# Two decoder layers written out in the program instead of looped over, and the modulation weights dealt 2, 1, 2, 1 over the input projection

**Profiler page.** How to read it: one execution, slowest core, us unless ns; L and a number is a source line. 1 busy time by engine, 2 the same in 40 slices (tenths; PEclk the granted TensorE clock), 3 DMA queues, 4 the chain that set the end, 5 groups by cost and what they waited for, 6 DMA issues and landing times.

```text
span 1736.6 us, 29088 instructions
## 1 busy us (share of the span) xinstructions
PE 1642.3 (95%) x11856; PEld 1202.7 (69%) x11856; DVE 574.5 (33%) x1109; ACT 379.4 (22%) x715; POOL 19.4 (1%) x26
## 2 busy tenths in 40 slices
PE   3998999999999999999989989999999999999997
PEld 2786988666666666666658869887666666666665
DVE  6585765111111111111135847561111111111113
ACT  2032012222222222222230320121222222222222
POOL 0002000000000000000000020000000000000000
PEclk8999999999999999999999999999999999999998
DMA  9985012899999999994668851118999999999952
GB/s 385 379 291 202 13 49 98 359 417 417 418 397 399 393 402 388 400 399 190 257 244 322 293 192 48 50 52 353 416 416 418 407 392 395 394 401 393 394 236 98
DMA packets 128484, 528.17 MB, mean 304 GB/s; under 512 B 11350, under 2 KB 51228, under 8 KB 86812
## 3 DMA queue, kind: packets, MB, share of 16 engines
q1 hardware_dynamic: 124240, 525.47, 77.1%
q10 hardware_dynamic: 4172, 1.68, 0.4%
HBM read 526.07 MB, written 1.05 MB: 304 GB/s over the span
## 4 chain that ended last, share of the span: by engine, by line
PE 86%; DMA 4%; DVE 4%; ACT 3%; issue 1%; ACTq 1%; SPq 0%; PEld 0%; DVEq 0%; PEldq 0%
PE bank L1217 85%; ACT scratch L497 3%; DMA ring<-in_w_in 2%; DMA con<-in_consts 2%; PE bank L1220 1%; DVE scratch L944 1%; DMA ring<-in_we_up 1%; ACTq L540 0%; DVE scratch L913 0%; ACT hT L520 0%; DVE scratch L916 0%; DVE scratch L965 0%; DVE scratch L911 0%; DVE scratch L962 0%; DVE scratch L963 0%
## 5 line engine op out<-in xcount | busy, mean ns | idle before, releaser
L1217 PE MATMUL bank<-scratch 128*64 128x256 f32 (+6 forms) x4104 | 512.4, 374 | 17.1 <-DVE scratch L918 5.1
L1217 PEld LDWEIGHTS bank<-scratch 128*64 128x64 f32 (+2 forms) x4104 | 335.5, 156 | 179.3 <-issue 79.9
L1217 PE MATMUL bank<-ring,scratch 128*64 128x256 f32 (+1 forms) x2800 | 379.6, 426 | 4.4 <-DMA ring<-in_we_up 2.9
L497 ACT COPY scratch<-bank 128x512 f32<-128x512 f32 (+2 forms) x293 | 161.7, 558 | 931.4 <-PE bank L1217 903.9
L1217 PEld LDWEIGHTS bank<-ring,scratch 128*64 128x64 f32 x2800 | 199.3, 138 | 164.8 <-issue 82.9
L1217 PE MATMUL bank<-hT,ring 128*128 128x256 f32 x1184 | 266.5, 385 | 19.5 <-ACT hT L520 11.3
L1217 PEld LDWEIGHTS bank<-hT,ring 128*128 128x128 f32 x1184 | 226.3, 193 | 54.4 <-issue 11.8
L1133 DVE SCALAR_TENSOR_TENSOR y_lower<-bank,scratch,y_upper 128x512 fp32r<-128x512 f32 x128 | 96.1, 751 | 358.8 <-ACT y_upper L682 358.8
L682 ACT ACTIVATE y_upper<-bank,scratch 128x512 fp32r<-128x512 f32 x128 | 87.9, 687 | 268.1 <-PE bank L1217 268.1
L1123 DVE TENSOR_REDUCE scratch<-bank 64x1 f32<-64x2 f32 x64 | 9.7, 151 | 404.6 <-PE bank L1217 404.6
L1217 PE MATMUL bank<-onehots_turned,y_upper 128*128 128x256 f32 x512 | 126.1, 284 | 3.1 <-DVE y_lower L1133 3.1
(11 more groups left out here) (209 smaller groups left out, 933.9 us busy)
## 6 DMA issues: line engine op xcount, KB each, us to landing
ring<-in_we_gate SPq DMA_DIRECT2D x70, 1024.0 KB, 8.6
ring<-in_we_up SPq DMA_DIRECT2D x70, 1024.0 KB, 12.6
ring<-in_we_down SPq DMA_DIRECT2D x70, 1024.0 KB, 10.1
scratch<-in_we_gate SPq DMA_DIRECT2D x64, 1024.0 KB, 8.9
scratch<-in_we_up SPq DMA_DIRECT2D x64, 1024.0 KB, 12.9
scratch<-in_we_down SPq DMA_DIRECT2D x64, 1024.0 KB, 10.3
ring<-in_w_ada SPq DMA_DIRECT2D x48, 1024.0 KB, 9.5
ring<-in_w_in SPq DMA_DIRECT2D x24, 1024.0 KB, 9.1
```

The lines of the kernel that those rows point to most:

```text
L497: nc.scalar.copy(out_, in_).then_inc(S[told], 1)
L1217: return nc.tensor.matmul(out_, lhsT, rhs, start=start, stop=stop, **kw)
```

**Old kernel.**

- median of 3 runs: 1744.13 us (1740.26 to 1747.02)
- the profiled execution's own time: 1738.39 us
- its span, first to last instruction: 1736.6 us
- PE busy: 1642.3 us, 95%
- DVE, ACT, POOL busy: 574.5, 379.4, 19.4 us
- read from memory: 526.07 MB

**Computes.**

```python
mod = jnp.einsum('bd,ldm->lbm', jax.nn.silu(c), w_ada) + b_ada[:, None, :]   # w_ada: (2, 1024, 6144)
for l in range(DEPTH):                                                       # DEPTH = 2
    shift1, scale1, gate1, shift2, scale2, gate2 = jnp.split(mod[l][:, None, :], 6, axis=-1)
    h = rms_norm(x, norm1_g[l]) * (1.0 + scale1) + shift1
    p = h @ w_in[l]                                  # (256, 1024) @ (1024, 3200)
    y = [rwkv7_mixer(p[:, :1408]), retention_mixer(p[:, 1408:2944]), pool_mixer(p[:, 2944:])]
    x = x + gate1 * (concat(y) @ w_out[l])
    h = rms_norm(x, norm2_g[l]) * (1.0 + scale2) + shift2
    x = x + gate2 * moe_ffn(h, ...)                  # 64 experts, top 8 of each token, one shared expert
return rms_norm(x, final_g)
```

**Patch.** The five loops over the layers become Python loops, so that each engine's program holds the body twice, with the layer number as a constant. The table of mod items becomes 2, 1, 2, 1, ..., and VectorE's places for them move: 9 of them before its work on in 0 to in 5 (12 before), 2 after "shifted" (1), 1 after "kk_squares" (1), 2 after "kk_clamped" (1), 2 after "bonus_in" (1). SP's test `If(l < L - 1)` goes. `sem_inc(S["sync_steps"], 1)` is added in `next_layer` and after one of SP's waits; nothing waits on that semaphore.

```diff
-MOD_ITEMS_AFTER = (2, 2, 2, 2, 2, 2, 1, 1, 1, 1, 0, 0, 0)
+MOD_ITEMS_AFTER = (2, 1, 2, 1, 2, 1, 2, 1, 2, 1, 1, 0, 0)
...
             eng.wait_ge(cleared, l + 2)
+            eng.sem_inc(S["sync_steps"], 1)
...
-            with sp.Fori(0, L) as l:
+            for l in range(L):
...
                             sp.wait_ge(mix_used, l * N_PE + before + m + 1)
+                            sp.sem_inc(S["sync_steps"], 1)
...
-                with sp.If(l < L - 1):
+                if l < L - 1:
                     for i in range(EARLY_ITEMS):
-                        load_item((l + 1) & 1, i)
-                with sp.Else():
-                    sp.nop()
+                        load_item(l + 1, i)
...
-            with dve.Fori(0, L) as l:
+            for l in range(L):
...
-                for m in range(12):
+                for m in range(9):
                     mod_item(m)
...
                 tell(last, "shifted")
-                mod_item(12)
+                mod_item(9)
+                mod_item(10)
...
                 tell(v.tensor_tensor(t2, t1, t1, ALU.mult), "kk_squares")
-                mod_item(13)
+                mod_item(11)
...
                 tell(last, "kk_clamped")
-                mod_item(14)
+                mod_item(12)
+                mod_item(13)
...
                 tell(last, "bonus_in")
+                mod_item(14)
                 mod_item(15)
...
-            with pe.Fori(0, L) as l:
+            for l in range(L):
```

More of the change, by code:

```diff
@@ L442, in _ @@
         def _(pool):
-            with pool.Fori(0, L) as l:
+            for l in range(L):
                 pool.wait_ge(S["p_copied"], N_IN)
@@ L534, in _ @@
             turned_sums(3, 0, 2, nextmod).then_inc(S["next_handed"], 1)
-            with act.Fori(0, L) as l:
+            for l in range(L):
                 modulate(0)
@@ L544, in _ @@
                 load(wrt[:, :, :], w_router[l, :, :].rearrange("(k p) n -> p k n", p=P))
-                load(rbias[:, :], router_bias[bass.ds(l, 1), :].to_broadcast([P, NEXP]))
+                load(rbias[:, :], router_bias[l:l + 1, :].to_broadcast([P, NEXP]))
                 act.wait_ge(S["poolw_zeroed"], 1)
```

**Outcome.** Run time went down by 1.2%.

| | before | after |
|---|---|---|
| median of the runs beside each other | 1745.55 us (4 runs, 1740.26 to 1747.02) | 1723.96 us (4 runs, 1719.72 to 1724.62) |
| profiled execution, its span | 1738.39, 1736.6 us | 1724.62, 1722.8 us |
| granted clock over the span | 0.984 | 0.983 |

The ratio is 0.9877, with a 95% interval of 0.9849 to 0.9904: 21.6 us or 1.2% faster, and right at the lower edge of the range (1724). The spans of the two profiled executions differ by only 13.8 us, and the forecast sum was 13.6. Why the medians and the profiles give different gains is taken apart behind the experiments.

The account below looks back on a forecast made before the run. TensorE was taken as the bound, busy 95%, leaving gains only in the input projections and layer boundary: -5.5 -2.9 +1.2 -3.0 -3.4 = -13.6 us, from the 1744.1 us median to 1730.5 us; range 1724 to 1739.

Parts of the forecast that it names:

- The hole: Layer boundary: VectorE's unexplained wait, read as instruction fetch after the jump back, goes; 5.5 us off, bounds 0 and 5.8.
- The rival with the hole kept: Layer boundary: straight code waits for fetches too, so only 6.4 us are gained, 1737.7 us; 12 in 100.
- the slower one: Expert loop's second copy: its jumps back wait for fetches, 5.5 us each, 33 us in one layer, 1764; 6 in 100.
- The clock: Start of layer 2's projection: TensorE no longer multiplies at half speed after the shorter idle; 2.9 us off, bounds 0 and 2.9.
- the clock falls all the same: Start of layer 2: 2.5 us idle still drops the clock; gain 10.7 us, 1733.4 us; 10 in 100.
- half clock behind the start of layer 2: Sign in the profile after that would show the forecast wrong; clock 1.00 was expected from the start of that projection.
- ScalarE late in layer 2: Ahead of in 2 of layer 2: TensorE waits for ScalarE's first copy at 918.6; 1.2 us given back, bounds 0 and 1.6.
- The 1.58 us of layer 1 stay: Layer 1's input projection: TensorE's 1.58 us wait for ScalarE's late first copy remains, untouched by any ring order.
- The waits for in items: Input projections: TensorE's waits for landing in items all go with mod items spread; 3.0 us layer 1, 3.4 us layer 2.
- VectorE's side: Mod items moved into VectorE's chain cost nothing; cover left: 1.3 us after in 7, 1.6 at "bonus_in", 0.8 at "keys_ready".
- Register work and doubled code: These, with the two semaphore increments, cost nothing, since TensorE is filled in the experts and they run ahead of it.
- 2 us either way: Mixers: other clock falls may come or go as everything shifts; 2 us either way, nothing in the sum.

Follow-up runs that it names:

- e1: Changed kernel with the old table of mod items and VectorE's old places, so only the layer loops are written out; 1738.63 us, ratio 0.9982.
- e3: The kernel before, unedited, run and profiled again; 1746.76 us, ratio 1.0012.
- e9: Changed kernel with 22 instead of 12 filler products at the end of each layer; 1725.53 us, ratio 0.9881.
- e2: Kernel before, layer loops kept, with the new mod item table, VectorE's new places and SP's one semaphore increment; 1734.81 us, ratio 0.9948.
- e10: Changed kernel with 22 instead of 12 fillers at each layer's end, plus 10 and 6 ahead of two mixer waits; 1717.83 us, ratio 0.9835.
- e7: Changed kernel with mod item 14 moved from behind "bonus_in" to ahead of the decay chain; 1730.39 us, ratio 0.9922.
- e11: Kernel before, with SP's weight transfers beyond the early items held until ScalarE has modulated the layer's first chunk; 1750.12 us, one run.
- e8: Kernel before with only VectorE's layer loop written out, the other engines still jumping back; 1741.62 us, one run.
- e4: The changed kernel, unedited, run and profiled again; 1725.04 us, ratio 0.9903.
- e12: The changed kernel, unedited, a third time, beside the runs with sized fillers; 1724.66 us, ratio 0.9875.

**Why the prediction was right or wrong, step by step.**

By stage, against the forecast's own terms (us):

| | forecast | measured |
|---|---|---|
| projection 1 | -3.0 | -4.7 |
| boundary | -5.5 | -5.5 |
| projection 2 | -3.4 -2.9 +1.2 = -5.1 | -5.8 |
| sum | -13.6 | -16.0 |

The sum is off by less than its terms, because misses cancel: the clock brought 1.7 us less than forecast, ScalarE's lateness that did not come 1.2 more, the waits of layer 2 1.2 more, and projection 1 1.7 more.

**The hole: right.** 14.37-8.84 = 5.53 us, and e1 shows that the loops alone bring it. The page "Runtime: NRT & Kernel Launch" of the Trainium skill, section "Instruction fetch mechanics", has a taken branch outside what is held wait for a fetch. The trace agrees: 5.50 us at the jump, 0.14 without it, 2.78 with the transfers held. The rival with the hole kept fell, and so did the slower one: no "issue" of some us stands at a loop's jump, and the experts take what they took.

**The clock: this step missed.** I took off 2.9 us because the clock had not fallen over a short idle stretch in layer 1. It fell here, for 3.4 us of multiplying instead of 5.7, and at half speed that loses 1.7 us instead of 2.9: the term was 1.2. My rival "the clock falls all the same" is what happened, and half clock behind the start of layer 2 was one of the signs that I had named for being wrong; 1.7 us were lost where the rival had 2.9. The step that failed is the comparison with the row from 150 us: the length of one idle stretch in one execution does not say whether the clock falls behind it. Nor was TensorE idle before: in the changed kernel it was busy for 2.00 us of each window of 2 from 892 to 900 us, at clock 1.00. And e3 shows that the same stretch of the old kernel is no constant:

```profile
151.76 2.93 PE L1217 MATMUL bank<-scratch 64*128 64x128 f32 x24 [2.53 <-DVE scratch L918]
```

That operation took 1.93 us in the first profile, 2.93 in this one: a fall followed the idle time in one execution and not in the other. e9 sizes what was left in the term: 96.16-94.47 = 1.7 us.

**ScalarE late in layer 2: missed.** The copy came at 916.84, not 918.6, and TensorE didn't wait. From the start of issuing to the copy it took 11.3 us, where before took 12.9. Half clock hid the lateness too, since in 0 and in 1 lasted 1.7 us longer; but e9 has full clock there, and its TensorE doesn't wait either (copy at 917.87, in 2 due 905.53+2 x 6.94 = 919.4).

**"The 1.58 us of layer 1 stay": wrong.** The copy came at 51.20 instead of 54.75, of which the small transfers' issue gave most: `rbias` took 1.01 us instead of 3.18, the four of `poolw` 2.41 instead of 3.42. I held constant addresses to be the only way to shorten it. e1 has them, with the old order of the ring, and keeps 3.44 and 3.37 us (copy at 53.96). e2 has the loop, with the new order, and takes 0.65 and 2.77 (copy at 52.10). So in layer 1 it is the order of the ring, with the places of the mod items that go with it, that frees ScalarE. In layer 2 it is another matter: `rbias` takes 0.48 us before and 0.60 after, and `poolw` 3.90 and 2.45, of which e1 has the short one (2.43) and e2 not (3.35). How one engine's issuing is held up there, the trace doesn't show. The two misses on ScalarE are 1.2 and 1.6 us, both in favour of the change.

**The waits for in items: right that all go; their size was low.** The idle column shows 0.73 us ahead of an item. But from start to start, 63.36 to 71.33, an item with such a wait took 7.97 us, against 55.49/8 = 6.94 for an undisturbed one (e10): each wait costs about 1.0, not 0.75, and layer 1 has four. Then layer 1 should give 4 x 1.0 + 1.58 = 5.6 us. It gave 4.7: the half clock over its start (0.50 at 42 to 44 us and 0.89 at 44 to 46, where before had 1.00 in both) took 2.5 us longer, which loses 1.2, and 0.3 is left over. In layer 2 the three waits cost 101.93-94.47-2.9 = 4.6 us, where the idle column shows 3.4; with the clock's 1.2 that is the 5.8 measured.

**VectorE's side: right.** Of the cover at "bonus_in" I forecast 1.6 us left: ready at 120.61+0.88 = 121.49, taken at 123.12. At "keys_ready" I forecast 0.8: ready at 130.48, transposes at 131.32. The wait for the sums after in 7 was to shrink from 3.64 to 1.3 us and is 0.37. e7 shows in layer 1 that the cover at "bonus_in" is about what I counted.

**Register work and doubled code: right.** The experts' windows agree, with 98.57 us busy of 100.

**From the sum to the medians.** I set the sum off against the median (1744.1), as if a profile and a median differed by a constant. They don't. Over 57 executions of the kernel before (e3's 12 and the 45 that ran beside the experiments) the span follows the mean granted clock: 13.9 us shorter for each 0.01 more, correlation -0.96. Their mean is 0.9791 at 1741.9 us; the 16 of the changed kernel have 0.9831 at 1722.6, and every one of them lies between 0.982 and 0.984, where before had 0.974 to 0.986. The line of before at 0.9831 stands at 1736.3. So of the 19.3 us between the means, 13.7 are there at equal clock, and 5.6 go with the higher clock. By the same line e1 lies 3.9 us and e2 11.0 us under the kernel before. The forecast put "2 us either way" on such falls and nothing in the sum. By this reckoning that is the larger part of the distance from 1730.5 to 1724.0. It rests on a line through many runs and not on an experiment. That the profiles' 13.8 us and these 13.7 stand so near the forecast's 13.6 is luck: the stages gave 16.0, and in the two profiles the rest gave 2.2 back. Why the changed kernel's clock is nearly the same from run to run, and that of the kernel before is not, stays open; e1 scatters as before does (0.973 to 0.985 in 12 runs), e2 less (0.976 to 0.980 in 6), which points at the spread, but the runs don't settle it.

**What to carry to other kernels.**

Look at the chain of work at each jump back of a long outer loop: time there that nothing explains, with instruction packets on the queues, can go with writing the loop out. Do it in all engines at once, since more than one can have such a hole. Size a wait between matmuls from start to start against an undisturbed item, not from the idle column. Before you hold a sum against a median, plot span against mean granted clock over the runs: falls of the clock outside the changed stages can move the median as much as a stage does. Before you lay a fall to your change, look whether it stands ahead of the first changed instruction. Size fillers to end with the wait: those that outlasted it gave back in the stages what the clock gained.

**What the runs showed of the hardware that I had not expected.**

- The hole behind the outer jump is 5.5 us on VectorE with the queues full of weights, 2.8 us with them held (e11), and 6.75 us on ScalarE (e8).
- Two executions of one kernel differ by 9 us in span with the same instructions, 56.8 against 84.4 us at half clock.
- Issuing one small transfer on ScalarE in layer 1 (`rbias`) takes 3.1 to 3.4 us with the old order of the large ones on SP (before, e1, e3, e8) and 0.65 to 1.2 us with the new one (after, e2, e4 to e7, e9, e10, e12); in layer 2 of the kernel before it takes 0.48 us.
- Filling a gap in front of a stage to its end kept the stage at full clock (e9: 94.47 us instead of 96.16).
- TensorE's clock fell at about 904 us behind only 2.45 us of idle time, with the engine busy at full clock up to it, and did so in all three profiles of the changed kernel; behind the 2.54 us ahead of 152 us in the kernel before it fell in one profile of two.
